# Value and gate weights of the second half, and all value weights, multiplied unsplit in fp32, with chunks and side work in another order

**Profiler page.** The page is one execution under the profiler, slowest core; times in us unless marked ns, Lnnn a source line. Parts: engine busy times, 40 slices in busy tenths (PEclk is TensorE's granted clock), DMA queues, the critical chain, the costliest instruction groups (busy, mean ns, idle before and its releaser), DMA issues.

```text
span 772.4 us, 9160 instructions; the slowest of 8 cores (765.5 to 772.4 us)
## 1 busy us (share of the span) xinstructions
PE 672.9 (87%) x3294; PEld 451.4 (58%) x3294; DVE 603.2 (78%) x852; ACT 576.4 (75%) x942; POOL 26.8 (3%) x34
## 2 busy tenths in 40 slices
PE   8987599879678989799999988988888889889977
PEld 5765377637447989555556645555545445545544
DVE  3643659966864996689989988887879788979887
ACT  3638648767565976878998878787878777888875
POOL 0000003200000420000000000000000000000000
PEclk9997789999898999999999999999999999999999
DMA  8997454443799440199999999999999999999993
GB/s 243 322 338 266 157 190 167 148 148 140 231 338 350 171 164 2 23 327 341 344 347 333 334 342 343 344 332 341 335 342 345 337 339 330 345 344 342 333 336 143
DMA packets 30539, 212.35 MB, mean 275 GB/s; under 512 B 3547, under 2 KB 3547, under 8 KB 5595
## 3 DMA queue, kind: packets, MB, share of 16 engines
q1 hardware_dynamic: 30493, 211.76, 80.9%
HBM read 211.22 MB, written 0.52 MB: 274 GB/s over the span
## 4 chain that ended last, share of the span: by engine, by line
DMA 41%; PE 21%; DVE 20%; ACT 13%; issue 4%; SPq 1%; ACTq 0%; DVEq 0%
DMA w_raw<-w_up_dram 22%; DMA w_raw<-w_down_dram 13%; DVE w_low L793 9%; ACT w_high L489 6%; DMA w_raw<-w_in_dram 6%; DVE conv L853 3%; PE side L1091 3%; PE side L1093 2%; PE side L1092 2%; PE acc L1091 2%; PE acc L1093 2%; PE acc L1092 2%; DVE w_low L787 1%; PE acc L1273 1%; PE acc L1322 1%
## 5 line engine op out<-in xcount | busy, mean ns | idle before, releaser
L793 DVE TENSOR_TENSOR w_low<-w_raw,w_high 128x1024 fp32r<-128x1024 f32 x376 | 447.1, 1221 | 126.3 <-ACT w_high L489 123.8
L489 ACT ACTIVATE w_high<-w_raw 128x1024 fp32r<-128x1024 f32 x376 | 384.7, 1057 | 121.9 <-DMA w_raw<-w_up_dram 39.0
L1091 PE MATMUL side<-w_high,h_high 128*66 128x512 f32 (+1 forms) x448 | 184.2, 411 | 22.5 <-DVE w_low L793 22.2
L1092 PE MATMUL side<-w_low,h_high 128*66 128x512 f32 (+1 forms) x448 | 179.8, 401 | 0.0
L1093 PE MATMUL side<-w_high,h_low 128*66 128x512 f32 (+1 forms) x448 | 179.3, 400 | 0.0
L1091 PEld LDWEIGHTS side<-w_high,h_high 128*66 128x66 f32 (+1 forms) x448 | 64.7, 144 | 80.6 <-DVE w_low L793 46.1
L1322 PE MATMUL acc<-w_high,hidden_parts 128*128 128x512 f32 x176 | 76.9, 437 | 18.3 <-DVE w_low L793 18.0
L1093 PEld LDWEIGHTS side<-w_high,h_low 128*66 128x66 f32 (+1 forms) x448 | 64.4, 144 | 42.5 <-issue 2.0
L1092 PEld LDWEIGHTS side<-w_low,h_high 128*66 128x66 f32 (+1 forms) x448 | 64.7, 144 | 34.9 <-issue 2.0
L1322 PE MATMUL acc<-w_low,hidden_parts 128*128 128x512 f32 x176 | 71.3, 405 | 0.0
L1091 PE MATMUL acc<-w_high,h_high 128*128 128x512 f32 x128 | 51.7, 404 | 9.4 <-DVE w_low L793 9.4
(11 more groups left out here) (146 smaller groups left out, 767.9 us busy)
## 6 DMA issues: line engine op xcount, KB each, us to landing
w_raw<-w_up_dram SPq DMA_DIRECT2D x88, 1024.0 KB, 33.7
w_raw<-w_down_dram SPq DMA_DIRECT2D x43, 1024.0 KB, 33.5
w_raw<-w_in_dram SPq DMA_DIRECT2D x39, 1024.0 KB, 6.4
w_raw<-w_out_dram SPq DMA_DIRECT2D x16, 1024.0 KB, 13.9
x_raw<-x_t_dram SPq DMA_DIRECT2D x8, 512.0 KB, 15.8
stat_rows<-x_tok_dram SPq DMA_DIRECT2D x4, 1024.0 KB, 24.1
w_raw<-x_tok_dram SPq DMA_DIRECT2D x4, 1024.0 KB, 14.9
w_raw<-w_in_dram SPq DMA_DIRECT2D x2, 512.0 KB, 8.5
```

The lines of the kernel that those rows point to most:

```text
L489: return nc.scalar.activation(*args, **kwargs)
L793: v.tensor_tensor(w_low[:, u % SPLITS, :], raw(u // 2)[:, HALF * half:HALF * (half + 1)], w_high[:, u % SPLITS, :].bitcast(F32), ALU.subtr ...
L1091: mm(bank, high(j), wh, start=first and j == 0, stop=False)
L1092: mm(bank, high(j), wl, start=False, stop=False)
```

**Starting point.**

| | before |
|---|---|
| measured, median of 3 | 777.88 us |
| profiled execution, its own time | 774.16 us |
| span of its slowest core | 772.4 us |
| TensorE busy | 672.9 us (87%) |
| VectorE busy | 603.2 us (78%) |
| ScalarE busy | 576.4 us (75%) |
| GpSimd busy | 26.8 us (3%) |
| DMA | 212.35 MB, mean 275 GB/s |

**Computes.**

```python
D_MODEL, SEQ, CONV_CH, ATTN_WIDTH, HEAD_DIM, N_HEADS, FFN_DIM = 2048, 512, 1024, 1024, 128, 8, 5632
PATTERNS = ((128, 1), (512, 4), (2048, 16))       # (window, dilation)

h = rmsnorm(x, norm1_g)
u = h @ w_in                                      # 2048 -> 2*1024 (value|gate) + 3*1024 (q|k|v)
# convolution group
a = u[..., :1024] * sigmoid(u[..., 1024:2048])
a = silu(layernorm(depthwise_conv_31(a)))
# attention group, 8 heads: q, k normed per head, three dilated windows
# mixed by their softmax denominators, ALiBi slopes
b = dilated_attention(q, k, v)
x = x + concat([a, b]) @ w_out
h2 = rmsnorm(x, norm2_g)
g, val = split(depthwise_conv_3(h2 @ w_up))       # 2048 -> 2*5632
x = x + (silu(g) * val) @ w_down                  # all in float32
```

**Modification.** The value and gate chunks of the second half and all value-weight chunks are no longer split: TensorE reads them from their slots in fp32, one matmul where there were three. GpSimd adds h_high and h_low once to h_plain for the former; mixed is kept as one fp32 tile, with no mixed_low. The five split buffers are counted by split units alone. A slot that held an unsplit chunk is free when its unit is multiplied, not when it is split. The first k chunks come ahead of value and gate, all the side work is issued at other units, and slots are given out in another order: the last eight w_in chunks ahead of the mixing already use the slots over h.

```diff
-    plan = [k[0][0], k[0][1], value[0][0], gate[0][0], k[0][2], value[0][1], gate[0][1], k[0][3]]
-    plan += [value[0][2], gate[0][2], value[0][3], gate[0][3]]
-    plan += [k[1][0]] + q[0][0:2] + [k[1][1]] + q[0][2:] + [k[1][2]] + q[1] + [k[1][3]]
+    plan = [k[0][0], k[0][1], k[0][2], value[0][0], gate[0][0], k[0][3]]
+    for kg in range(1, 4):
+        plan += [value[0][kg], gate[0][kg]]
+    plan += [k[1][0]] + q[0] + [k[1][1]] + q[1][0:2] + [k[1][2]] + q[1][2:] + [k[1][3]]
...
-MIX_ORDER = [4, 5, 0, 1, 6, 7, 2, 3, 8, 9, 10, 11]
-LATER_ORDER = MIX_ORDER + [S_PROBS, S_PROBS_END, S_CONV, S_MIXED, S_KEYS]
+EARLY_ORDER = [4, 5, 0, 6, 7, 1, 2, 8, 9, 3, 10, 11]
+MIX_ORDER = [4, 5, 0, 6, 7, S_KEYS, 1, 2, 8, 9, 3, 10, 11]
+LATER_ORDER = MIX_ORDER[:8] + [S_PROBS, S_PROBS_END, S_MIXED, 8, 9, S_CONV, 3, 10, 11]
+EARLY = C_MIX - 2 * DT // KC
+def is_plain(chunk):
+    return chunk[0] in ("value", "gate") and chunk[1] == 1 or chunk[0] == "v"
...
-        X_SPLIT = (None, None, None, None, 2, 3, 5, 7)
-        STATS = {10: 0, 11: 1, 12: 2, 13: 3}
+        X_SPLIT = (None, None, None, None, 1, 2, 6, 7)
+        STATS = {6: 0, 7: 1, 9: 2, 10: 3}
...
-        CONV = {30: 4, 31: 4, 36: 3, 37: 2, 46: 3,
+        CONV = {34: 3, 35: 3, 40: 3, 41: 3, 46: 2, 47: 2,
                 66: 1, 68: 1, 70: 4, 71: 4, 76: 3, 77: 3}
...
-        K_SQUARE, K_PREP, K_SCALE, K_TURN = (16, 48), (17, 49), (19, 52), ((22, 24), (56, 57))
-        SCORE = [[38, 40, 42, 44], [58, 59, 60, 62]]
-        PROBS = [[40, 42, 44, 46], [60, 61, 63, 65]]
+        K_SQUARE, K_PREP, K_SCALE, K_TURN = (12, 48), (13, 49), (16, 51), ((26, 30), (55, 56))
+        SCORE = [[36, 38, 40, 41], [57, 58, 60, 61]]
+        PROBS = [[40, 41, 42, 44], [60, 61, 63, 65]]
...
-                    sp.wait_ge(w_low_ready, 2 * before + 2)
+                if before is not None and plain[before]:
+                    sp.wait_ge(unit_done, 2 * before + 2)
+                elif before is not None:
+                    sp.wait_ge(w_low_ready, splits_before[2 * before + 1] + 1)
...
+            g.tensor_tensor(h_plain[:], h_high[:, :, 0:GROWS].bitcast(F32), h_low[:, :, 0:GROWS].bitcast(F32), ALU.add
+                            ).then_inc(h_plain_ready, 1)
...
+                    if plain[u // 2]:
+                        pe.wait_ge(h_plain_ready, 1)
+                        half = KC // 2 * (u % 2)
+                        for j in range(KC // 2):
+                            done = mm(side[0:GROWS, bank, :], h_plain[:, kt + j, :],
+                                      raw(u // 2)[:, NCOL * (half + j):NCOL * (half + j + 1)],
+                                      start=first and j == 0, stop=last and j == KC // 2 - 1)
...
-                            mm(dst, yh, wh, start=first and j == 0 and hh == 0, stop=False, skip_group_check=True)
-                            mm(dst, yh, wl, start=False, stop=False, skip_group_check=True)
-                            done = mm(dst, yl, wh, start=False, stop=last and j == KC // 2 - 1 and hh == HB - 1,
-                                      skip_group_check=True)
+                            done = mm(side[0:QROWS, i, P * hh:P * (hh + 1)], mixed[:, i, t, QROWS * hh:QROWS * (hh + 1)],
+                                      raw(u // 2)[:, NCOL * t + P * hh:NCOL * t + P * (hh + 1)],
+                                      start=first and j == 0 and hh == 0,
+                                      stop=last and j == KC // 2 - 1 and hh == HB - 1, skip_group_check=True)
```

More of the change, by code:

```diff
@@ L158 @@
 SLOTS = S_CONV + 1
-MIX_ORDER = [4, 5, 0, 1, 6, 7, 2, 3, 8, 9, 10, 11]
-LATER_ORDER = MIX_ORDER + [S_PROBS, S_PROBS_END, S_CONV, S_MIXED, S_KEYS]
+EARLY_ORDER = [4, 5, 0, 6, 7, 1, 2, 8, 9, 3, 10, 11]
[4 more added lines that the diff above has]
+    return chunk[0] in ("value", "gate") and chunk[1] == 1 or chunk[0] == "v"
 def slot_plan():
     used, last, plan = [0] * SLOTS, {}, []
-    order = MIX_ORDER + [S_KEYS] + MIX_ORDER + [S_PROBS, S_PROBS_END, S_CONV, S_MIXED, S_KEYS]
+    order = EARLY_ORDER + MIX_ORDER
     for c in range(CHUNKS):
-        if c < C_MIX:
+        if c < EARLY:
             slot = c % BASE_SLOTS
-        elif c < C_MIX + len(order):
-            slot = order[c - C_MIX]
+        elif c < EARLY + len(order):
+            slot = order[c - EARLY]
         else:
-            slot = LATER_ORDER[(c - C_MIX - len(order)) % len(LATER_ORDER)]
+            slot = LATER_ORDER[(c - EARLY - len(order)) % len(LATER_ORDER)]
         used[slot] += 1
@@ L184, in hybrid_encoder_layer @@
     plan, slots = chunk_plan(), slot_plan()
+    plain = [is_plain(chunk) for chunk in plan]
+    split_units = [u for u in range(UNITS) if not plain[u // 2]]
+    splits_before = [sum(not plain[n // 2] for n in range(u)) for u in range(UNITS)]
     with ExitStack() as ctx:
@@ L245, in hybrid_encoder_layer @@
         stat_rows = [place(f"stat_rows{n}", [P, KEYS, NCOL], F32, r + slot_bytes * n)[0] for n in range(3)]
-        mixed_high, e = place("mixed_high", [P, 2, KC, HB * QROWS], F32R, r)
-        mixed_low, e = place("mixed_low", [P, 2, KC, HB * QROWS], F32R, e)
+        mixed, e = place("mixed", [P, 2, KC, HB * QROWS], F32, r)
+        e = r + 2 * (e - r)
         o = max(o, place_slot(S_KEYS, e))
@@ L256, in hybrid_encoder_layer @@
         probs_t_low, o = place("probs_t_low", [P, 2, KEYS, HB * QROWS], F32R, o)
+        h_plain, o = place("h_plain", [P, DT, GROWS], F32, o)
         e = place_slot(S_PROBS_END, place_slot(S_PROBS, r))
@@ L323, in hybrid_encoder_layer @@
         w_high_ready, w_low_ready, unit_done = sem("w_high_ready"), sem("w_low_ready"), sem("unit_done")
-        x_squared, h_high_ready, h_low_ready = sem("x_squared"), sem("h_high_ready"), sem("h_low_ready")
+        x_squared, h_high_ready, h_low_ready, h_plain_ready = (sem(n) for n in (
+            "x_squared", "h_high_ready", "h_low_ready", "h_plain_ready"))
         q_root_made, q_root_ready, newton_step = sem("q_root_made"), sem("q_root_ready"), sem("newton_step")
@@ L339, in hybrid_encoder_layer @@
             "block_done", "k_rows_ready", "k_squared", "k_scaled", "k_turned", "k_high_ready", "k_low_ready"))
-        mixed_made, mixed_high_ready, mixed_low_ready = (sem(n) for n in (
-            "mixed_made", "mixed_high_ready", "mixed_low_ready"))
+        mixed_made, mixed_ready = sem("mixed_made"), sem("mixed_ready")
         bias_ready, score_made, max_ready, exp_done, sum_inverted, probs_ready = (sem(n) for n in (
@@ L417, in fetch @@
                 src = x_tok[kg] if stage == "rows" else w[kg, n]
-                if before is not None:
-                    sp.wait_ge(w_low_ready, 2 * before + 2)
+                if before is not None and plain[before]:
+                    sp.wait_ge(unit_done, 2 * before + 2)
+                elif before is not None:
+                    sp.wait_ge(w_low_ready, splits_before[2 * before + 1] + 1)
                 elif S_TOKENS <= slot < S_TOKENS + 8:
-                    sp.wait_ge(unit_done, 2 * (C_MIX - 2 * DT // KC + 2 * ((slot - S_TOKENS) // 2 + 1)))
+                    last = max(at for at, chunk in enumerate(plan) if chunk[0] in ("k", "q")
+                               and chunk[2] == (slot - S_TOKENS) // 2)
+                    sp.wait_ge(unit_done, 2 * last + 2)
                 elif slot == S_KEYS:
@@ L460, in _ @@
             fetch(3)
+            fetch(4)
             fetch_x(6)
             fetch_x(7)
-            fetch(4)
+            fetch(5)
             fetch_stat_rows(0)
             fetch_stat_rows(1)
-            fetch(5)
             fetch(6)
+            fetch(7)
             fetch_stat_rows(2)
@@ L471, in _ @@
             sp.dma_start(par[:, P_G2:], params[:, P_G2:]).then_inc(params_in, 16)
-            for c in range(7, CHUNKS):
+            for c in range(8, CHUNKS):
                 fetch(c)
@@ L491, in split_high @@
             def split_high(u):
-                if u >= UNITS:
+                if u >= UNITS or plain[u // 2]:
                     return
-                c, half = u // 2, u % 2
+                c, half, n = u // 2, u % 2, splits_before[u]
                 if u == 0:
@@ L501, in split_high @@
                     act.wait_ge(w_arrived[slots[c][0]], 16 * slots[c][1])
-                if u >= SPLITS:
-                    act.wait_ge(unit_done, used_until(u - SPLITS) + 1)
+                if n >= SPLITS:
+                    act.wait_ge(unit_done, used_until(split_units[n - SPLITS]) + 1)
                 if plan[c][0] == "rows":
                     for j in range(KC // 2):
-                        last = activate(w_high[:, u % SPLITS, NCOL * j:NCOL * (j + 1)],
+                        last = activate(w_high[:, n % SPLITS, NCOL * j:NCOL * (j + 1)],
                                         raw(c)[:, HALF * half + NCOL * j:HALF * half + NCOL * (j + 1)], ACT.Copy,
@@ L510, in split_high @@
                 else:
-                    activate(w_high[:, u % SPLITS, :], raw(c)[:, HALF * half:HALF * (half + 1)], ACT.Copy
```

(69 more changed lines are left out.)

5 lines of the change are left out of this document (3 added, 2 removed).

**Outcome.** New time over old: 0.9552, so faster.

| | before | after |
|---|---|---|
| measured, median | 777.23 us (4 runs) | 741.47 us (4 runs, 740.46 to 746.81) |
| ratio, 95% interval | | 0.9552 [0.9503, 0.9602] |
| span of the slowest core | 772.4 us | 738.7 us |
| TensorE busy | 672.9 us (87%) | 668.9 us (91%) |
| VectorE busy | 603.2 us (78%) | 556.1 us (75%) |

The forecast was 766 us with a range of 753 to 779. In the run of 746.81 us two of the eight cores show a granted clock of 0.91 to 0.92, where the same cores have 0.98 to 0.99 in the other three.

The account below looks back on a forecast made before the run. The prediction took the weight stream to fill the DMA engines from 320 us on, so that only an earlier output projection counts. Its terms, -12 - 2 - 3 + 5 = -12 us, gave 766 us, range 753 to 779.

Parts of the forecast that it names:

- what is won ahead of w_out reaches the end: Weight stream from 320 us on: it fills the DMA engines, so each microsecond saved before the output projection should reach the end.
- the score chain queues behind splits: Second half's key and score chain, 188 to 241 us: it waits behind residual splits, some 20 us of them; 12 us saved.
- an unsplit fp32 product costs four column passes against three: TensorE, unsplit products: 213 ns more on each of 32 wide ones, 53 ns on each of 128 narrow; 6.8 us each.
- the value weights cost 5 us in the mixing, with 3 won back by lighter engines: Mixing, TensorE taken as 100% busy: narrow products charged 5 us; lighter engines ahead of the output projection may give 3 us.
- the new order is worth 2 us: Ahead of the output projection: earlier keys and steadier slots may give 2 us.

**Why the prediction was right and wrong.**

**The main cause.** The change makes the kernel 35.8 us faster (777.23 to 741.47 us, ratio 0.9552), and in the traces all of it is won before the w_out stage. Two causes of like size make nearly all of it: the new order, and the residual splits that no longer stand in the way of the score chain (keys, scores, softmax). The order of chunks, fetches and side work, put alone into the kernel before, gave a ratio of 0.9769 against it, thus 18 us ((1 - 0.9769) x 777.23). The 16 residual splits of the second half's value and gate chunks, taken away from ScalarE and VectorE, are worth 15.7 us: made again in the kernel after and read by nobody, they raised the ratio to 0.9753 (763.54 us, where the kernel before took 781.73 on that chip). Unsplit value weights add 4 us: split again, they lengthened the mixing from 76.2 to 80.2 us. The three sum to 37.7 us; they were measured on different chips and with intervals of up to half a per cent, so 15.7 can be off by 5. Counted the other way, the kernel with the new order alone lies 17 us above the kernel after ((0.9769 - 0.9552) x 777.23), which is what the unsplit chunks bring together with the new slots. The slots were not tried alone; but with the new slots and the splits made again the score stretch is as long as with the old ones (54.5 and 53.1 us), so they aren't what shortens it.

**That what is won ahead of w_out reaches the end** was right. The first w_out product starts 33.7 us earlier (320.8 to 287.1 us) and the span ends 33.7 us earlier (772.4 to 738.7); the stream behind it runs at 340 and 339 GB/s.

**That the score chain queues behind splits** was right as a mechanism, and its size was somewhat too small: 12 us predicted, 15.7 us measured, 13.6 by the stretch itself. The stretch from the last k rows to the last probabilities took 53.1 us before and 39.5 after; with the splits made and thrown away it took 54.5 us, and with the new order but all splits 53.1 again. So it isn't the new place of the scores, nor TensorE's waits for split parts; and where the splits were thrown away, TensorE's waits for VectorE's part of the score chain made 9.8 of its 10.0 us of idle time. Whether it is the time of the splits on the two engines or the waits for slots and split buffers that come with them was not told apart. The prediction counted the splits in the chain but not what they do to TensorE. Before, TensorE was granted 0.92 of its clock in this stretch, after 1.00. With the splits thrown away the same 160 matmul records took 44.5 us of TensorE instead of 39.3, at 0.91: of 15 us, 10 were idle time and 5 came with a slower clock. The windows before, of the score stretch and of the mixing, in the columns of the windows above:

```profile
187.30:240.50 53.20, 38.96 (x192) 28.08 (x190) 37.24 (x58) 34.70 (x50) 0.00 (x0) 0.92 0.85 283
240.50:320.80 80.30, 70.43 (x740) 69.72 (x741) 61.03 (x138) 60.17 (x141) 13.03 (x15) 0.95 0.36 128
```

The Trainium skill, TensorE: Matmul & The Clock Gate, says under What's actually happening that the gate follows how busy the array has been and knows 1.2 and 2.4 GHz; the trace agrees, with eight equal records in 3.43 us at the full clock and in 5.49 us (wholly at the lower level they would take twice 3.43, thus 6.86), right behind 3.54 us of waiting.

**That an unsplit fp32 product costs four column passes against three** was right. A wide one (512 columns) takes two records of 0.43 us, 0.86 us, where three fp32r matmuls of 512 columns at the full clock take 0.23 us each, 0.69 us, as those of the scores in the chain of the kernel after:

```profile
188.55 0.23 PE acc L1227
188.78 0.23 PE acc L1228
189.01 0.23 PE acc L1229
```

That is 0.17 us more, and the prediction had taken 0.213. A narrow one (128 columns) takes 2 x 0.109 = 0.22 us where three took 0.06 each, 0.18. That is 5 us for the 128 narrow ones, where the prediction had 6.8 and charged 5. The Trainium skill, FP8 and Floating Point Precision, counts four passes for true FP32 under TensorE Precision Notes; the trace agrees, as 0.86 us is four times 0.215 and a single fp32r matmul takes 0.23.

**That the value weights cost 5 us in the mixing, with 3 won back by lighter engines,** was wrong in its sum. The window 280 to 300 us, TensorE 100% busy, was taken for the whole stretch. Over all 80.4 us of the mixing TensorE was idle for 10 us (70.4 busy) and its clock was 0.95. With the splits and the mixed residuals gone it idles 3.8 of 76.2 us. Idle time fell by 6 us, busy time rose by 2, and 4 us were won where 2 were to be lost.

**That the new order is worth 2 us** was the step that failed most: it is worth 18. 12 us of them come before the first GLU: the first twelve chunks, their fetches and the squares of the token rows, put alone into the kernel before, gave a ratio of 0.9844 and the first GLU at 95.0 instead of 106.2 us. The trace of before had them. ScalarE sat idle for 9.4 us until 60.95 us, waiting for the eighth chunk, the last of the first k block, which had been issued at 35.55 us, after all 4 MB of token rows and the tables. From the queue's timeline, ScalarE's timeline and the windows of the kernel before:

```profile
15.57 1.15 SPq L449 DMA_DIRECT2D stat_rows<-x_tok_dram  x2
31.00 1.34 SPq L449 DMA_DIRECT2D stat_rows<-x_tok_dram  x2
35.55 68.09 SPq L442 DMA_DIRECT2D w_raw<-w_in_dram  x11
```

```profile
60.95 1.06 ACT L489 ACTIVATE w_high<-w_raw 128x1024 fp32r<-128x1024 f32 x1 [9.40 <-DMA w_raw<-w_in_dram]
```

```profile
80.00:100.00 20.00, 10.46 (x36) 6.72 (x35) 13.99 (x16) 12.09 (x15) 0.00 (x0) 0.72 0.46 157
```

Only then came the squares of those rows, and the first k rows left at 79.7 us; TensorE meanwhile had 10.5 of 20 us busy from 80 to 100 us, at a clock of 0.72. The new front, those twelve chunks, completes that k block with the sixth chunk, fetches it ahead of the token rows, and makes the squares while ScalarE has slack: k rows at 66.1 us. No part of this that was tried does all of it. The earlier fetches alone gave 0.9981 [0.995, 1.0013], where the trace has the split of the ninth chunk waiting 5.28 us for its data and the last squares behind it; the order of chunks with the earlier squares, but the old fetches, gave 0.9915. The earlier squares were not tried without the new order of chunks. The rest, 18 less 12 us, comes with the order of q, the second k block and the first heads' scores (first w_out product at 306.0 us with the whole order, at 309.3 with the front alone). Which of those moves does it was not tried and stays open.

**What to carry to other kernels.**

Ahead of a stage bound by its weight stream, measure leads at points that both kernels pass, not busy shares: an engine that is 100% busy in one window can be idle 10 of 80 us around it. Where engines work in order, work made ahead for one engine stands in the way of a serial chain of others, and it may pay to give the multiplying engine a third more passes to be rid of it. A long first wait for a DMA deserves a question of its own: what lies ahead of it in the queue, and which work stands behind the instruction that waits.

**What was not expected of the hardware.**

In the score stretch idle gaps went with a further loss on TensorE: with splits made and thrown away in the kernel after, the same 160 records took 5.2 us more TensorE time, at a granted clock of 0.91 instead of 1.00, on top of the 10 us of idle time. And an unsplit fp32 product with 128 columns cost only 0.22 us against 0.18 us for the three fp32r matmuls, a fifth more and not a third. Each short fp32r matmul starts 60 ns after the one before, while a quarter of the unsplit product takes 54 ns (0.109 / 2). The timeline of TensorE before (start, length):

```profile
287.58 0.22 PE L1290 MATMUL side<-w_high,mixed_high 128*66 128x128 f32 x1
287.64 0.22 PE L1291 MATMUL side<-w_low,mixed_high 128*66 128x128 f32 x1
287.70 0.22 PE L1292 MATMUL side<-w_high,mixed_low 128*66 128x128 f32 x1
```

The lengths overlap; it is the starts that give the rate.
